# The order of each engine's work up to the routing: a plan of jobs with lengths and buffers in place of one common list

## The edit

A `Job` has an engine, an assumed length in nanoseconds, the jobs it comes after, and the banks and buffers it takes and gives back. `Plan.run` goes through assumed time: whenever an engine is free it is given the most urgent job that is ready and whose buffers are free. What comes out is one order for each engine, and the bank and buffer numbers; each engine then runs its own order instead of its part of the common list. The instructions of a step stay as they are, apart from a few waits that are added. All generators with fixed distances go. The order of the weights' DMA stays. The lines with `-` are an excerpt of what goes.

```diff
+class Place:
+    def __init__(self, pool, only=None):
+        self.pool, self.only, self.value = pool, only, None
+def settled(what):
+    if isinstance(what, Place):
+        return what.value
+    if isinstance(what, (list, tuple)):
+        return type(what)(settled(o) for o in what)
+    return what
+class Job:
+    def __init__(self, engine, length, step, after, behind, takes, gives, spare, table, rank, n):
+        self.engine, self.length, self.step, self.takes, self.gives = engine, length, step, takes, gives
+        self.spare, self.table, self.rank, self.n = spare, table, rank, n
+        self.after, self.behind, self.then, self.follow, self.left = after, behind, [], [], 0
+        self.started = self.ended = None
+    BEHIND = {"PE": 200, "ACT": 140, "DVE": 115, "SP": 3000}
+        self.jobs, self.order = [], {"PE": [], "ACT": [], "DVE": [], "SP": []}
+        self.free = {"bank": deque((b, 0) for b in range(8)), "sq": deque(("sq", i, 0) for i in range(2)),
+                     "nt": deque(("nt", i, 0) for i in range(2))}
+        for name in ("E", "K", "Q"):
+            self.free[name] = deque((name, i, 0) for i in range(2))
+        for name in ("row", "heads", "gla", "hg", "c"):
+            self.free[name] = deque([(name, 0, 0)])
+        self.split, self.multiplied = 0, 0
+    def job(self, engine, length, *step, after=(), behind=(), takes=(), gives=(), spare=0, table=None, rank=0):
+        j = Job(engine, length, step, [a for a in after if a], [b for b in behind if b], takes, gives, spare, table, rank,
+                len(self.jobs))
+        self.jobs.append(j)
+        return j
+    def fits(self, j):
+        wanted = {}
+        for o in j.takes:
+            if o.only is not None and all(f[0] != o.only for f in self.free[o.pool]):
+                return False
+            wanted[o.pool] = wanted.get(o.pool, 0) + 1
+        return all(len(self.free[p]) >= n + (j.spare if p == "bank" else 0) for p, n in wanted.items())
+    def start(self, j):
+        for o in j.takes:
+            pool = self.free[o.pool]
+            got = pool.popleft() if o.only is None else next(f for f in pool if f[0] == o.only)
+            if o.only is not None:
+                pool.remove(got)
+            o.value = (*got[:-1], got[-1] + 1)
+        if j.step:
+            self.order[j.engine].append(j)
+    def end(self, j):
+        for o in j.gives:
+            self.free[o.pool].append(o.value)
+    def urgency(self, j):
+        if j.step[:1] == ("split",):
+            ahead = self.split - self.multiplied
+            return (3 if ahead <= 3 else 1, -j.n)
+        if j.step[:1] == ("mult",):
+            return (1, -j.n)
+        return (2 + j.rank, -j.n)
+    def run(self):
+        for j in self.jobs:
+            j.left = len(j.after) + len(j.behind)
+            for a in j.after:
+                a.then.append(j)
+            for b in j.behind:
+                b.follow.append(j)
+        ready = {e: [j for j in self.jobs if j.engine == e and not j.left] for e in self.order}
+        busy, table = dict.fromkeys(self.order, 0), [None]
+        events, now, ended = [], 0, 0
+        def released(js):
+            for o in js:
+                o.left -= 1
+                if not o.left:
+                    ready[o.engine].append(o)
+        while True:
+            moved = True
+            while moved:
+                moved = False
+                for e in self.order:
+                    if busy[e] > now or not ready[e]:
+                        continue
+                    able = [j for j in ready[e] if self.fits(j)]
+                    if not able:
+                        continue
+                    j = max(able, key=self.urgency)
+                    ready[e].remove(j)
+                    self.start(j)
+                    length = j.length
+                    if j.table and j.table != table[0]:
+                        length, table[0] = length + 1290, j.table
+                    j.started, busy[e] = now, now + length
+                    events.append((now + length, 0, j.n, None))
+                    events.append((now + length + (self.BEHIND[e] if j.length else 0), 1, j.n, j))
+                    if j.step[:1] == ("mult",):
+                        self.multiplied += 1
+                    released(j.follow)
+                    moved = True
+            if not events:
+                break
+            now = min(events, key=lambda o: o[0])[0]
+            over = sorted((o for o in events if o[0] == now), key=lambda o: o[1:3])
+            events = [o for o in events if o[0] > now]
+            for _, _, _, j in over:
+                if j is not None:
+                    if j.step[:1] == ("split",) and j.engine == "DVE":
+                        self.split += 1
+                    j.ended = now
+                    ended += 1
+                    self.end(j)
+                    released(j.then)
+        assert ended == len(self.jobs), next((j.engine, j.step[0]) for j in self.jobs if j.ended is None)
+        self.filled = [0] * 8
+        for b, n in self.free["bank"]:
+            self.filled[b] = n
+        self.order = {e: [settled(j.step) for j in js] for e, js in self.order.items()}
...
+    def pe(length, *step, **more):
+        return P.job("PE", length, *step, **more)
...
+    def a(n):
+        return 55 + 0.84 * n
+    def v(n):
+        return 60 + 1.07 * n
+    def r(n):
+        return n / 2.4 + 13
+    def f(n):
+        return max(1.68 * n, 218)
+    TURN, TINY, TINY_ACT, GAP = 109, 195, 240, 60
...
+    def split(p):
+        u, kp, n, _ = P.pieces[p]
+        hi.append(act(1.23 * n, "split", p, after=[load(u), used[p - NRW] if p >= NRW else None], behind=hi[-1:]))
+        lo.append(dve(1.19 * n if uses[u][0] != "split" or not uses[u][4] else 1.3 * n, "split", p, after=hi[-1:], behind=lo[-1:]))
+        if ends[u] == cursor[0] - 1:
+            P.ends[u] = ("lo", p)
+            placed[u] = lo[-1]
+    def piece(lhs, k, jobs, first, final, after=(), takes=(), spare=0):
+        p = len(P.pieces)
         P.pieces.append(parts[cursor[0]])
         cursor[0] += 1
+        split(p)
+        length = sum(3 * r(256 if t is None else n) for t, c0, n, B, o in jobs)
+        used.append(pe(length, "mult", p, lhs, k, jobs, first, final, after=[lo[p], *after], behind=used[-1:], takes=takes,
+                       spare=spare))
+        P.final[lhs] = p
+        return used[-1]
+    def mult(lhs, jobs, ready):
+        bs = banks(1 + max(j[3] for j in jobs))
+        at = [(t, c0, n, bs[b], o) for t, c0, n, b, o in jobs]
+        for k in range(8):
+            one = piece(lhs, k, at, k == 0, k == 7, after=[done["T", ready, k // 2 * 2]], takes=bs if k == 0 else (), spare=1)
+        return bs, one
...
-    def piece(lhs, k, jobs, first, final):
-        while not queue:
-            assert prepare()
-        p = queue.popleft()
-        while prepare():
-            pass
-        add("mult", p, lhs, k, jobs, first, final)
-        P.final[lhs] = p
-        tick()
...
+    def heads(l, what, bs, final):
+        n = 256 if what in ("qm", "mk") else 512
+        rows = "mem" if what == "mk" else l
+        sq, nt = [Place("sq"), Place("sq")], [Place("nt"), Place("nt")]
+        more = 2 * a(256) if n == 256 else 0
+        one = act(more + 2 * a(n), "heads sq", l, what, bs, sq, after=[final, done["rstd", rows] if more else None], takes=sq,
+                  table=SILU if what == "qm" else None)
+        G = Place("heads")
+        two = dve(2 * v(n) + 2 * TINY, "heads sum", l, what, sq, after=[one, done["rstd", rows]], takes=[G], gives=sq)
+        three = act(2 * TINY_ACT, "heads root", l, what, after=[two], table=EXP_LN)
+        four = dve(4 * TINY + 2 * v(n), "heads norm", l, what, bs, nt, after=[three], takes=nt, gives=[G, *bs])
+        for t in range(2):
+            B = bank()
+            five = pe(n // 128 * TURN + GAP, "turn k", l, what, t, nt[t], B, after=[four], takes=[B], gives=[nt[t]])
+            done[what, l, t] = act(a(n), "turn k", l, what, t, nt[t], B, after=[five], gives=[B])
+        return one
...
-    def heads(l, what, bs):
-        yield from until(lambda: P.left("sq", 2))
-        sq, nt = [P.take("sq") for _ in range(2)], []
-        add("heads sq", l, what, bs, sq)
-        def normed():
-            if not P.left("nt", 2):
-                return False
-            nt.extend(P.take("nt") for _ in range(2))
-            add("heads norm", l, what, bs, nt)
-            put(*bs)
-        def turned(t):
-            def one():
-                B = get()
-                add("turn k", l, what, t, nt[t], B)
-                put(B)
-                P.give(nt[t])
-                done.add((what, l, t))
-            return one
-        chain((1, step("heads sum", l, what, sq, buffers=sq)), (1, step("heads root", l, what)), (1, normed),
-              (2 if what == "k" else 3, turned(0)), (1, turned(1)))
...
+    group(0)
+    compressed("cq", 384)
```

(260 more changed lines are left out.)

575 lines of the change are left out of this document (138 added, 437 removed).

## The program it belongs to

```python
def first_block(x, mem, ...):
    for l in range(2):
        h = rms_norm(x, g_pre[l])
        qa, ka, va, ga, qb, kb, vb, gb, rb, qm, gm = split(h @ w_in[l])
        oa = moba_attention(norm(qa), norm(ka), va) * silu(ga)       # 8 heads, causal softmax
        log_a = log_sigmoid(rb @ w_gate_up[l] + b_gate_up[l]) / 16
        ob = rms_norm(gla_attention(qb, kb, vb, log_a), g_gla_out[l]) * silu(gb)
        mk, mv = split(rms_norm(mem, g_mem[l]) @ w_mem_kv[l])
        om = mem_attention(norm(qm), norm(mk), mv) * silu(gm)        # 4 heads
        x = x + concat([oa, ob, om]) @ w_out[l]
    return x

def second_block(x, ...):
    z = rmsnorm(x) @ w_in
    hq, hf, hi, hg, cq, ckv, kr, gate_a, gate_b = split(z)
    o_a = hgrn2_mixer(hq, hf, hi, hg, lb)                            # chunked, with a state
    o_b = mla_mixer(cq, ckv, kr, positions, w_uq, w_ukv)             # 8 heads, causal softmax
    y = sigmoid(gate_a) * (o_a @ w_branch_hgrn) + sigmoid(gate_b) * (o_b @ w_branch_mla)
    x = x + y @ w_out
    x = x + hierarchical_moe(rmsnorm(x))      # one group of 8, two experts in it, SwiGLU, 64 x 6 MB
    return rmsnorm(x) * final_norm_w
```

## The kernel as it stood

| | |
|---|---|
| median of 3 runs (lowest to highest) | 1598.34 us (1598.05 to 1600.03) |
| profiled execution: span | 1595.1 us |
| TensorE busy | 1448.5 us (91%) |
| VectorE busy | 615.4 us (39%) |
| ScalarE busy | 499.9 us (31%) |
| HBM read over the span | 310 GB/s |

### Profiler output for the unedited kernel

One profiled execution on the slowest core, in us unless ns is written; L12 is line 12 of the kernel. 1 busy time (PEld: TensorE's weight loads), 2 busy tenths in 40 slices (PEclk: granted clock), 3 DMA queues, 4 the chain that ended last, 5 costly groups with the idle time before them and its releaser, 6 DMA issues.

```text
span 1595.1 us, 22438 instructions
## 1 busy us (share of the span) xinstructions
PE 1448.5 (91%) x9489; PEld 884.3 (55%) x9489; DVE 615.4 (39%) x1366; ACT 499.9 (31%) x1090; POOL 0.2 (0%) x4
## 2 busy tenths in 40 slices
PE   8999998999999999999999988888888888888886
PEld 7767876778777888644444433433433433433332
DVE  6777666776655657621222111111211211211112
ACT  6666665766546755201111011001001001001102
POOL 0000000000000000000000000000000000000000
PEclk9999999999999999999999999999999999999999
DMA  7422442343233585899999999999999999999995
GB/s 273 170 106 106 146 159 106 132 145 139 83 127 115 186 310 211 329 396 429 426 426 428 428 427 427 427 426 428 427 427 428 427 427 428 427 427 427 427 427 239
DMA packets 71482, 496.53 MB, mean 311 GB/s; under 512 B 6192, under 2 KB 10576, under 8 KB 46288
## 3 DMA queue, kind: packets, MB, share of 16 engines
q1 hardware_dynamic: 71376, 495.03, 75.9%
HBM read 493.96 MB, written 1.05 MB: 310 GB/s over the span
## 4 chain that ended last, share of the span: by engine, by line
DMA 43%; PE 43%; DVE 8%; ACT 5%; issue 1%; SPq 0%; DVEq 0%; ACTq 0%
DMA arena<-in_expert_w 42%; PE ps L1147 17%; PE ps L1525 5%; PE ps L1532 4%; DVE arena L2105 2%; PE ps L1144 2%; PE ps L1552 2%; DVE w_lo L2105 2%; PE ps L1563 2%; ACT arena L1677 2%; ACT w_hi L1680 1%; PE ps L1258 1%; PE ps L1502 1%; PE ps L1127 1%; DMA arena<-in_w_mem_kv 1%
## 5 line engine op out<-in xcount | busy, mean ns | idle before, releaser
L1525 PE MATMUL ps<-arena 128*32 128x512 f32 x2048 | 248.8, 604 | 92.0 <-DMA arena<-in_expert_w 91.8
L2102 DVE COPY arena<-ps 128x512 f32<-128x512 f32 (+2 forms) x203 | 114.8, 588 | 510.2 <-PE ps L1525 411.6
L1680 ACT ACTIVATE arena<-ps 128x512 f32<-128x512 f32 (+6 forms) x244 | 121.2, 499 | 543.0 <-PE ps L1552 292.2
L2105 DVE TENSOR_TENSOR w_lo<-arena,w_hi 128x512 fp32r<-128x512 f32 (+2 forms) x304 | 200.5, 672 | 146.0 <-ACT w_hi L1680 145.1
L1532 PE MATMUL ps<-arena 128*128 128x512 f32 x504 | 250.3, 619 | 0.0
L1680 ACT ACTIVATE w_hi<-arena 128x512 fp32r<-128x512 f32 (+2 forms) x320 | 193.3, 620 | 76.7 <-PE ps L1147 67.6
L1525 PEld LDWEIGHTS ps<-arena 128*32 128x32 f32 x2048 | 55.7, 110 | 235.3 <-DMA arena<-in_expert_w 145.6
L1147 PE MATMUL ps<-w_hi,hT_hi 128*128 128x512 f32 (+3 forms) x448 | 177.3, 396 | 2.8 <-DVE w_lo L2105 1.3
L1563 PEld LDWEIGHTS ps<-arena 128*128 128x128 f32 x1024 | 130.2, 193 | 87.0 <-issue 82.8
L1147 PE MATMUL ps<-w_lo,hT_hi 128*128 128x512 f32 (+3 forms) x448 | 167.7, 374 | 0.0
L1147 PE MATMUL ps<-w_hi,hT_lo 128*128 128x512 f32 (+3 forms) x448 | 167.6, 374 | 0.0
(11 more groups left out here) (156 smaller groups left out, 1353.1 us busy)
## 6 DMA issues: line engine op xcount, KB each, us to landing
arena<-in_expert_w SPq DMA_DIRECT2D x192, 2048.0 KB, 41.5
arena<-in_w_in SPq DMA_DIRECT2D x24, 2048.0 KB, 7.8
arena<-in_w_out SPq DMA_DIRECT2D x6, 2048.0 KB, 7.9
arena<-in_w_mem_kv SPq DMA_DIRECT2D x2, 2048.0 KB, 12.0
arena<-in_w_branch_hgrn SPq DMA_DIRECT2D x2, 2048.0 KB, 10.1
arena<-in_w_branch_mla SPq DMA_DIRECT2D x2, 2048.0 KB, 8.5
arena<-in_w_in SPq DMA_DIRECT2D x2, 1536.0 KB, 8.1
arena<-in_mla_w_uq SPq DMA_DIRECT2D x2, 1152.0 KB, 5.4
```

What stands on the lines that cost most here:

```text
L1525: o = e.matmul(B[32 * j:32 * j + 32, :], Xs[:, k, q:q + 32], Wn[:, k, :], start=i == 0, stop=i == 1)
L1680: return e.activation(o, i, ACTF.Copy, scale=scale)
L2102: return e.tensor_copy(o, i)
L2105: return e.tensor_tensor(o, a, b, op)
```

## On the chip

New time over old: 0.9846, so faster.

| | before | after |
|---|---|---|
| median of 4 runs (lowest to highest) | 1598.39 us (1598.05 to 1600.03) | 1573.61 us (1571.1 to 1627.37) |
| ratio, 95% interval | | 0.9846, 0.9828 to 0.9865 |
| profiled execution: span | 1595.1 us | 1569.2 us |
| first 128x512 piece of the last branch projections starts | 581.9 us | 558.6 us |
| last piece of the front part starts | 653.0 us | 628.1 us |

The highest of the four runs after was disturbed (its mean granted clock is 0.848, that of the others 0.989 to 0.994) and is not in the ratio; the middle of the other three is 1572.41 us. The kernel is 1.5% faster, and nearly all of it is there when the last piece of the front part is multiplied: 24.9 us of the 25.9 us between the spans.

The account below looks back on a forecast made before the run. Up to the routing TensorE's in-order work and the VectorE and ScalarE chains feeding it bound the kernel, from 700 us the DMA. 1598.3 - 22 (a sixth of 128 us) = 1576 us, 8 times in 10 between 1554 and 1606.

Parts of the forecast that it names:

- the stream of the experts' weights starts after the front part: From 700 us on, DMA-bound at 427 GB/s; the stream waits for the front's last multiplication, so time saved before comes off the end.
- TensorE runs piece on piece from the last projections on: From 546 to about 650 us TensorE already multiplies without gaps (186 matmuls in 42.19 us), so little to gain there.
- a sixth of the 128 us: Saving taken as recovered, 22 us, from the five ACT and DVE chain entries, 18.3% of the first 700 us.
- ScalarE and VectorE are two thirds busy or less: Before the routing, both engines were said to have room to move their work forward; no size given.
- the ends of the two layers are latency that no order removes: Layer ends, with first loads and the barrier, were said to stay whatever the order; no size given.
- The way to the slower side: Wrong assumed lengths block an engine behind an unready job; two such waits more, about 7 us, give 1605 us; slower 0.21.
- The prediction's example for such a wait: Existing blocking in the kernel before, placed at the linear attention: 7.0 us in two waits, up to 3.6 us each.

## Afterwards

### Why the prediction was right

The main cause: every engine's order was planned together with the others', so that TensorE has pieces to multiply while the chains of the mixers pass through ScalarE and VectorE. Its standing still ahead of the last piece of the front part (starts that come 0.25 us or more later than in the median after the same shape) fell from 37 to 19 us, and the kernel from 1598.4 to 1573.6 us. With the old order put back on all three engines, up to the second block's softmax heads, it kept only 0.36% of the 1.54%; with it put back on TensorE alone 0.62%, on ScalarE and VectorE 0.46%. In these three the standing still is 30 to 32 us. The parts don't add: either side in its old order loses most of the gain. That the other side then waits at the old places fits this, but no run shows it by itself.

A smaller part of the gain came with TensorE's granted clock, which no step of the prediction has. Behind its longest waits TensorE ran at half the clock for a while: 13.6 us in all up to the last piece before, 3.4 us after. Counted by its starts that cost 6 us before and 1.5 us after, which makes about 5 of the 25 us, an estimate; 3.5 us of it are part of the fall from 37 to 19 as well. It is not the main part: with TensorE's old order put back alone these stretches were 3.4 us as well, and the kernel lost three fifths of the gain.

- That the stream of the experts' weights starts after the front part and runs at a fixed rate, so that the front's gain comes off the end, held: the last piece starts 24.9 us earlier, the span is 25.9 us shorter, and the stream runs at 427 GB/s in both.
- That TensorE runs piece on piece from the last projections on, and that little is to be had there, held: from the first piece of the branch projections to the last piece it takes 69.5 us in place of 71.1.
- The size held, 24.8 us measured against 22, but by luck: the step that gave it was a guess, a sixth of the 128 us that the five largest entries of ScalarE and VectorE had on the chain of work that ended last (a sixth is 21.3 us). All time of the two engines on that chain fell by 62 us, from 190 to 128 of the first 700 us, while the kernel's time fell by 25. With TensorE's order put back alone it was only 103 us, and that kernel is slower than the changed one. So a chain's share is no measure of what can be recovered.
- That ScalarE and VectorE are two thirds busy or less, which left room to move their work forward, was read a little low (VectorE was busy for 70.5 of the first 100 us), but the room was there: both do nearly the same work in a front part that is 25 us shorter.
- That the ends of the two layers are latency that no order removes was wrong in its first part. The output projections at these ends shrank from 32.2 to 22.0 us in layer 0 and from 31.9 to 22.0 in layer 1, because the attention's heads no longer stood between their pieces: the last values in layer 0 are multiplied at 144.2 in place of 172.0 us.
- The way to the slower side, assumed lengths that are wrong so that a fixed order blocks an engine, did not come about: TensorE's longest wait up to 670 us that is not for a first load is 2.4 us. The prediction's example for such a wait, 7.0 us in the kernel before, belongs to the scores of the memory attention, not to the linear attention, and it vanished.
- Those 7.0 us were no simple reserve either. With these scores put two pieces later in the kernel before, the wait stayed 7.0 us and the kernel became 0.25% slower (1.0014 to 1.0037).
- Of the plan's rules one was taken out alone: with splits always ahead of the chains' steps the kernel lost 0.52%, 8 us. That the rest of the loss that the old orders of ScalarE and VectorE bring (0.56%) is in how the chains' steps stand to each other and to the pieces is what remains, and not shown by a run.

Open is the 0.36% that stays with all three old orders. In the profiled executions 7.2 us of lead are there at 491 us, while TensorE's order and the number of table loads are still those of before: about 3 us of it go with the clock, and the rest lies between the banks, the added waits, two moved steps and the scatter of the runs.

### What to carry to other kernels

When several engines run fixed lists in order, look for the bottleneck engine's standing still by its starts, not by its busy time, and ask which work that was ready could have filled it; here it was attention heads that stood between later pieces. Plan all lists together, from lengths and buffers: with the lists of one side alone replanned the kernel kept 0.46% or 0.62% of 1.54%, and one distance moved by hand only moved its wait. Before counting such a wait as a gain, see what ends it after the step is moved, on every engine that the step touches.

### What the runs showed of the hardware

Changing ScalarE's table cost what the instruction takes and little more. In the changed kernel each load up to 640 us but the first starts 17 to 19 ns after the activation before it ends, and the activation behind it starts 11 or 12 ns after its end. Around 77 us (start, duration):

```profile
76.17 1.14 ACT L1599 ACTIVATE w_hi<-arena 128x512 fp32r<-128x512 f32 x2
77.33 1.28 ACT L1591 ACT_TABLE_LOAD   x1
78.62 0.84 ACT L1596 ACTIVATE arena<-ps,arena 128x256 f32<-128x256 f32 x2
```

The activation before the load ends at 77.31 us and the one after it starts at 78.62. The plan's order has 31 such loads up to 640 us in place of 27, about 5 us more of ScalarE, and is faster all the same. The Trainium skill, "ScalarE activation tables: per-element evaluation and per-set limits", section "What a function is on this engine", puts functions of two sets one load of 1283 ns apart; the trace's mean of 1283 ns agrees.

TensorE's granted clock fell to half, from 2.4 to 1.2 GHz, around the end of a long wait and came back 3.4 or 6.8 us later. Stretches of the kernel before (us busy on PE, PEld, DVE, ACT, POOL; clock; DMA share; GB/s):

```profile
102.90:106.30 3.40, 3.40 (x10) 2.14 (x9) 1.14 (x2) 1.38 (x6) 0.00 (x0) 0.50 1.05 402
246.30:253.10 6.80, 5.99 (x20) 3.66 (x21) 3.24 (x5) 1.40 (x7) 0.00 (x0) 0.50 0.86 310
410.10:413.50 3.40, 3.40 (x22) 2.21 (x21) 3.20 (x9) 1.48 (x5) 0.00 (x0) 0.50 0.81 305
```

The only one up to the last piece after the change:

```profile
12.70:16.10 3.40, 3.40 (x19) 3.40 (x18) 2.24 (x5) 1.23 (x4) 0.00 (x0) 0.50 1.04 384
```

Before, TensorE's three longest waits for another engine (3.4, 3.6 and 2.5 us) end at 101.5, 247.1 and 409.7 us; after, its longest (2.4 us) ends at 12.1 us. In the first stretch matmuls of the same shape start 0.43 us apart, behind it 0.23 us:

```profile
104.99 0.63 PE L1147 MATMUL ps<-w_hi,hT_lo 128*128 128x512 f32 x1
105.42 0.63 PE L1147 MATMUL ps<-w_hi,hT_hi 128*128 128x512 f32 x1
...
106.77 0.39 PE L1147 MATMUL ps<-w_lo,hT_hi 128*128 128x512 f32 x1
107.00 0.40 PE L1147 MATMUL ps<-w_hi,hT_lo 128*128 128x512 f32 x1
```

So in these places a wait of TensorE cost more than its length, and part of what was won by filling the waits is clock.
